# A hybrid decoder layer: another order for the instructions of phase 1

**Profiler page.** One profiled execution on the slowest core, in us unless ns is written; L12 is line 12 of the kernel. 1 busy time (PEld: TensorE's weight loads), 2 busy tenths in 40 slices (PEclk: granted clock), 3 DMA queues, 4 the chain that ended last, 5 costly groups with the idle time before them and its releaser, 6 DMA issues. The chain is left out here.

```text
span 3175.8 us, 76075 instructions; the slowest of 8 cores (3158.9 to 3175.9 us)
## 1 busy us (share of the span) xinstructions
PE 2770.5 (87%) x26151; PEld 1804.3 (57%) x26151; DVE 1642.2 (52%) x3846; ACT 2298.5 (72%) x3398; POOL 674.8 (21%) x830
## 2 busy tenths in 40 slices
PE   6777777787828999999899999599999999999998
PEld 3344443443416666666666666366666666666665
DVE  2777676777723242312111113267667666766665
ACT  2887888888738999989999999455555555555554
POOL 0424343333400010111111001022222222222222
PEclk9888888889958999999999999799999999999999
DMA  9322221211153333344320213201211111111100
GB/s 283 107 83 75 78 89 60 85 62 57 44 94 98 90 86 78 108 119 130 87 58 11 46 36 104 81 25 40 71 38 38 38 38 38 48 64 38 38 15 28
DMA packets 156226, 222.59 MB, mean 70 GB/s; under 512 B 11344, under 2 KB 120528, under 8 KB 154512
## 3 DMA queue, kind: packets, MB, share of 16 engines
q1 hardware_dynamic: 149056, 208.33, 22.9%
q0 software_dynamic: 4352, 8.46, 0.9%
q10 hardware_dynamic: 2448, 0.94, 0.1%
HBM read 165.14 MB, written 52.58 MB: 69 GB/s over the span
## 5 line engine op out<-in xcount | busy, mean ns | idle before, releaser
L1228 ACT ACTIVATE PP<-SB 128x1024 bf16<-128x1024 f32 (+1 forms) x1104 | 1008.9, 1101 | 62.0 <-PE SB L1169 46.9
L1575 ACT ACTIVATE ACC<-PU,FCB,FCW 128x256 f32<-128x256 f32 x704 | 395.5, 564 | 519.1 <-PE PU L1484 517.5
L1484 PE MATMUL PU<-HT,WUP 128*128 128x258 bf16 x5632 | 718.3, 274 | 13.6 <-DVE ACC L1657 6.8
L1484 PEld LDWEIGHTS PU<-HT,WUP 128*128 128x128 bf16 x5632 | 537.4, 98 | 209.9 <-issue 60.9
L1169 PE MATMUL SB<-HEAD 96*128 96x256 bf16 x4096 | 642.8, 277 | 8.2 <-issue 8.2
L1652 DVE SCALAR_TENSOR_TENSOR ACC<-PU,FCW,ACC 128x256 f32<-128x256 f32 x704 | 339.5, 483 | 353.6 <-ACT ACC L1575 353.1
L1202 PE MATMUL OB<-HEAD,PP 128*128 128x65 bf16 x8576 | 451.4, 195 | 43.9 <-issue 11.9
L1202 PEld LDWEIGHTS OB<-HEAD,PP 128*128 128x128 bf16 x8576 | 361.5, 98 | 202.0 <-issue 186.8
L1729 POOL TENSOR_TENSOR ACTT<-ACC 128x256 bf16<-128x256 f32 x352 | 256.3, 728 | 855.8 <-ACT ACC L1579 853.4
L1255 DVE RECIPROCAL RD<-OB 128x2 f32<-128x2 f32 x128 | 21.8, 170 | 662.5 <-PE OB L1202 662.2
L1169 PEld LDWEIGHTS SB<-HEAD 96*128 96x128 bf16 x4096 | 330.4, 98 | 39.3 <-issue 6.5
(11 more groups left out here) (200 smaller groups left out, 3114.9 us busy)
## 6 DMA issues: line engine op xcount, KB each, us to landing
X<-xs SPq DMA_DIRECT2D x16, 2048.0 KB, 10.9
STG<-w_up SPq DMA_DIRECT2D x22, 1024.0 KB, 5.5
STG<-w_ada SPq DMA_DIRECT2D x16, 1024.0 KB, 7.3
XD<-xs SPq DMA_DIRECT2D x16, 1024.0 KB, 5.7
out<-XD SPq DMA_DIRECT2D x16, 1024.0 KB, 5.0
STG<-w_down SPq DMA_DIRECT2D x11, 1024.0 KB, 5.2
GT<-w_in SPq DMA_DIRECT2D x8, 1024.0 KB, 16.2
KT_s<-KT SPq DMA_DIRECT2D x16, 512.0 KB, 2.9
```

Of the source, the lines that this page charges most:

```text
L1228: e.activation(out=PP[n % 4][:, 0:w], in_=SB[n % 3][:, 0:w], func=AF.Exp, scale=0.125).then_inc(p_ok, 1)
L1484: ins = e.matmul(PU[n % 3][:, 0:258], lhsT=WUP[:, kc, lo:lo + 128], rhs=HT3[q % 2][:, kc, :], start=kc == 0, stop=kc == 7)
L1575: e.activation(out=ACC[k % 3][:, half, :], in_=PU[n % 3][:, 0:256], func=AF.Identity, scale=FCW[:, mm, 0:1], bias=FCB[:, mm:mm + 1]).then_ ...
```

**Starting point.**

| what | value |
| --- | --- |
| time, median of 3 runs | 3184.91 us (3180.24 to 3187.44) |
| the profiled execution: time, span | 3178.16 us, 3175.9 us |
| spans of the 8 cores | 3158.9 to 3175.9 us |
| busy over the whole span: PE, ACT, DVE, POOL | 87%, 72%, 52%, 21% |
| one pair of phase 1 (first V matmul at 249.78 us, the next pair's at 300.33 us) | 50.6 us |
| granted TensorE clock from 260 to 400 us | 0.87 |

**Computes.**

```python
def rmsnorm(x, g):
    y = x * lax.rsqrt(jnp.mean(x * x, axis=-1, keepdims=True) + EPS)
    return y * g
...
h = rmsnorm(x, norm1_g) * (1.0 + sc1) + sh1
z = h @ w_in                       # 1024 -> 2560
q, k, v, xr, gr = split(z)
q = rmsnorm(q per head of 64); k = rmsnorm(k per head of 64)
attn = moba_attention(q, k, v)     # blocks of 256, a query sees its own block and 3 chosen by q . mean(k)
xr = causal_dwconv(xr, lru_conv_w, lru_conv_b)          # width 4
r = sigmoid(xr @ w_a + b_a); i = sigmoid(xr @ w_x + b_x)
log_a = -8 * r * softplus(-lam); a = exp(log_a)
u = sqrt(-expm1(2 * log_a)) * (i * xr)
h_t = a_t * h_(t-1) + u_t          # scan over the sequence
lru = h * gelu(gr)
mix = concat([rmsnorm(lru), rmsnorm(attn)])
x = x + g1 * (mix @ w_out)
...                                # the channel sub-layer: up, conv 3, SiLU gate, down
```

**Change tried.** Only orders change: the same operations run on the same operands and the same engines.

- ScalarE: `root` is split; its Ln stands behind the first key square and its Exp behind the first key's Exp. The four `stats` are made a pair further ahead (for p + 2 in place of p + 1) and stand from the last X eviction on, among the V and R banks. The four `norm` of the next pair stand one behind each key or query chain.
- VectorE: `choose` of a pair moves from ahead of that pair's GELU to the start of the next pair, behind the first half of `input_gate`; the second half, which needs the root, is now `gate_root`, behind the first `knorm`. Scans stand one place later.
- TensorE: `choice_tr` moves from behind the first `ksum` to behind the first Q bank, and `rsum` from ahead of the last X bank to behind it.

```diff
--- before.py
+++ after.py
@@ -403,8 +403,6 @@
                         feat("K", p, 0, 512, k_mm, True)
                         feat("K", p, 1, 512, k_mm)
                         ksum(p, 0)
-                        if p >= 1:
-                            choice_tr(p - 1, 256)
                         cast_by(p, 2)
                         feat("K", p, 2, 512, k_mm)
                         ksum(p, 1)
@@ -412,6 +410,8 @@
                         ksum(p, 2)
                         cast_by(p, 3)
                         feat_own("Q", p, 0, 0, q_mm)
+                        if p >= 1:
+                            choice_tr(p - 1, 256)
                         ksum(p, 3)
                         cast_by(p, 4)
                         feat_own("Q", p, 1, 0, q_mm)
@@ -422,9 +422,9 @@
                         feat("X", p, 1, 1536, x_mm)
                         cast_by(p, 6)
                         feat("X", p, 2, 1536, x_mm)
+                        feat("X", p, 3, 1536, x_mm)
                         if p >= 1:
                             rsum(p - 1, 256)
-                        feat("X", p, 3, 1536, x_mm)
                         if p + 1 < NP:
                             hn_round(p + 1, 0)
                         cast_by(p, 8)
@@ -570,9 +570,12 @@
                             e.wait_ge(sc_ok, 4 * p)
                         e.activation(out=I[:, c, :], in_=bank("I", p, c)[:], func=AF.Tanh, scale=0.5, bias=HBX[:, c:c + 1]).then_inc(i_ev, 1)
 
-                    def root(p):
+                    def root_ln(p):
                         e.wait_ge(a2_ok, 4 * p + 4)
-                        a.need(a.put(e.activation(out=R[:], in_=R[:], func=AF.Ln, scale=-0.25, bias=0.25)))
+                        a.put(e.activation(out=R[:], in_=R[:], func=AF.Ln, scale=-0.25, bias=0.25))
+
+                    def root_exp(p):
+                        a.need(a.n)
                         e.activation(out=R[:], in_=R[:], func=AF.Exp, scale=0.5).then_inc(om_ok, 1)
 
                     def ysquare(p, n):
@@ -642,59 +645,62 @@
                             norm(1, 2)
                             norm(1, 3)
                         else:
-                            root(p - 1)
-                            if nxt:
-                                stats(p + 1, 0)
                             ksquare(p, 0)
-                            if nxt:
-                                stats(p + 1, 1)
+                            root_ln(p - 1)
                             ksquare(p, 1)
                             kln(p, 0)
+                            kexp(p, 0)
+                            root_exp(p - 1)
                             if nxt:
-                                stats(p + 1, 2)
-                            kexp(p, 0)
+                                rstd(p + 1)
                             ksquare(p, 2)
                             kln(p, 1)
+                            kexp(p, 1)
                             if nxt:
-                                stats(p + 1, 3)
-                            kexp(p, 1)
+                                norm(p + 1, 0)
                             ksquare(p, 3)
                             kln(p, 2)
+                            kexp(p, 2)
                             if nxt:
-                                rstd(p + 1)
-                            kexp(p, 2)
+                                norm(p + 1, 1)
                             qsquare(p, 0)
                             kln(p, 3)
+                            kexp(p, 3)
                             if nxt:
-                                norm(p + 1, 0)
-                            kexp(p, 3)
+                                norm(p + 1, 2)
                             qsquare(p, 1)
                             qln(p, 0)
-                            if nxt:
-                                norm(p + 1, 1)
                             qexp(p, 0)
                             xevac(p, 0)
                             qln(p, 1)
-                            ysquare(p - 1, 256)
                             qexp(p, 1)
-                            xevac(p, 1)
-                            if nxt:
-                                norm(p + 1, 2)
-                            xevac(p, 2)
                             if nxt:
                                 norm(p + 1, 3)
+                            xevac(p, 1)
+                            ysquare(p - 1, 256)
+                            xevac(p, 2)
+                            xevac(p, 3)
+                        more = p + 2 < NP
+                        if more:
+                            stats(p + 2, 0)
+                        if p >= 1:
                             yrstd(p - 1, 256)
-                            xevac(p, 3)
                         vevac(p, 0)
+                        if more:
+                            stats(p + 2, 1)
                         vevac(p, 1)
                         rtanh(p, 0)
                         rtanh(p, 1)
                         vevac(p, 2)
+                        if more:
+                            stats(p + 2, 2)
                         aexp(p, 0)
                         aexp(p, 1)
                         rtanh(p, 2)
                         vevac(p, 3)
                         rtanh(p, 3)
+                        if more:
+                            stats(p + 2, 3)
                         aexp(p, 2)
                         aexp(p, 3)
                         gsquare(p, 0)
@@ -706,7 +712,8 @@
                         itanh(p, 3)
                         gtanh(p, 1)
 
-                    root(NP - 1)
+                    root_ln(NP - 1)
+                    root_exp(NP - 1)
                     e.wait_ge(q_mm, 2 * NP + 1)
                     e.wait_ge(qs_mm, 2 * NP)
                     e.activation(out=KSQ[0][:, 0:4 * NH], in_=RING[0][:, 0:4 * NH], func=AF.Square).then_inc(qsq_ok, 1)
@@ -794,6 +801,8 @@
                         e.wait_ge(i_ev, 4 * p + 4)
                         e.wait_ge(xc_ok, 4 * p + 4)
                         e.scalar_tensor_tensor(out=I[:], in0=I[:], scalar=1.0, in1=XC[:], op0=ALU.add, op1=ALU.mult).then_inc(ix_ok, 1)
+
+                    def gate_root(p):
                         e.wait_ge(om_ok, p + 1)
                         e.wait_ge(ix_ok, p + 1)
                         e.tensor_tensor(out=I[:], in0=I[:], in1=R[:], op=ALU.mult).then_inc(u_ok, 1)
@@ -886,18 +895,29 @@
                         nxt = p + 1 < NP
                         if p >= 1:
                             input_gate(p - 1)
-                        for c in range(4):
-                            knorm(p, c)
-                            if p == 0 and c >= 2:
-                                cast(c + 2)
-                            if c == 1 and p >= 1:
-                                choice_evac(p - 1, 256)
-                            if p >= 1:
-                                scan(p - 1, c)
-                        qnorm(p, 0)
-                        if p >= 1:
+                            choose(p - 1, 256)
+                            knorm(p, 0)
+                            gate_root(p - 1)
+                            knorm(p, 1)
+                            scan(p - 1, 0)
+                            knorm(p, 2)
+                            scan(p - 1, 1)
+                            choice_evac(p - 1, 256)
+                            knorm(p, 3)
+                            scan(p - 1, 2)
+                            qnorm(p, 0)
+                            scan(p - 1, 3)
+                            qnorm(p, 1)
                             mixed(p - 1)
-                        qnorm(p, 1)
+                        else:
+                            knorm(0, 0)
+                            knorm(0, 1)
+                            knorm(0, 2)
+                            cast(4)
+                            knorm(0, 3)
+                            cast(5)
+                            qnorm(0, 0)
+                            qnorm(0, 1)
                         conv2(p, 0)
                         if p == 0:
                             cast(6)
@@ -912,7 +932,6 @@
                         if nxt:
                             ht_evac(p + 1, 1)
                             ht_evac(p + 1, 2)
-                        choose(p, 256)
                         garg(p, 0)
                         if nxt:
                             ht_evac(p + 1, 3)
```

**After the run.** The kernel now needs 1.2% less time.

The changed kernel took 3151.17 us (median of 5 executions, 3143.26 to 3326.03) against 3184.59 us: the ratio is 0.9882, 95% interval 0.9865 to 0.9899. By the ratio that is 37.6 us less, 32 to 43 by the interval; 54 us were forecast. In a second round on another occasion the ratio was 0.9884 (0.9864 to 0.9904).

A forecast was written before the change was run, and what follows sets the result against it. Phase 1 was taken as bound by waits between TensorE and ScalarE, with a floor of 41.6 us of ScalarE work a pair. About 3.6 us less a pair over 15 pairs gave 54 us: 3131 us, range 3098 to 3162.

The forecast's parts named there:

- a ring: Phase 1: bounded by waits between TensorE and ScalarE, not by any engine's work; some 9 us of each pair are ScalarE's waits.
- The choice no longer ahead of the GELU: VectorE, ahead of the GELU argument: without the block choice there, that chain should come about 1.8 us sooner.
- the sum: Phase 1, ScalarE's new order laid end to end with traced durations: 46 to 48 us a pair, about 3.6 us less.
- The first key square free of the root: Head of a pair: the first key square no longer waits for the root, the second still does; no separate size given.
- The transposes stop waiting: TensorE's first transposes: rows all scaled before the X banks are emptied, ending a wait put at 3.1 us a pair.
- The statistics go where ScalarE waited: Four sets leave the key chains, where ScalarE sets the pace, for the V banks, where it waited 3.7 us a pair.
- the low clock: TensorE in phase 1: should lose fewer matmuls to the low clock after a wait; no size given.
- The rival, statistics delaying the banks behind them by 1 us each: V and R banks; with block choice delaying key norms, 1.5 us lost a pair, about 3207 us; slower by over 0.2%: 0.06.

**Why the prediction was right in direction, and too high in size.**

The forecast was 3131 us, 54 us faster, with the measured time inside its range; the kernel became 37.6 us faster (ratio 0.9882, 0.9865 to 0.9899).

**The main cause of the gain.** Phase 1 is a ring in which TensorE waits for ScalarE and VectorE in each pair, and the changed order makes a pair 2.5 us shorter on average, 15 times. Two things went: a wait of TensorE of 2.7 us ahead of the first transposes, with two V banks behind it that took 5.30 us in every pair and take 3.62 now, and about 1 us of the 3.5 us at the third I gate. What the third, the earlier key square, gave was mostly waited for again among the key sums, and one new wait of 3.2 us took part of the gain back. In sum TensorE's waits did not shrink: it is idle 12.6 us of a pair in place of 11.5. Its running time fell, from 39.7 to 35.6 us for the same matmuls, as the granted clock rose from 0.88 to 0.99.

The gain needs three parts at once. With the block choice alone put back ahead of the GELU the kernel took 1.0002 of the time before; with the row scalings alone put back, 1.0008; with the statistics alone put back among the key chains, 1.0010. Each part, undone alone, takes back all of the 37 us, so such worths can't be added up. In all three the granted clock fell again, to 0.92, 0.88 and 0.92. How much is the order alone and how much the clock is separated only in part: in pairs with their TensorE banks at full clock, the choice put back cost 1.4 us against the changed kernel's pairs of 47.7 us, and the statistics 2.4 (there one K bank was slow, in time otherwise waited); for the scalings there is no such pair. The split root and TensorE's own two moves were not put back alone, so their share is not known.

**The choice no longer ahead of the GELU: forecast 1.8 us a pair sooner.** Right place, and near in size: 1.4 us by the pairs at full clock. TensorE's wait at the third I gate fell from 3.5 to 2.6 us, and with the choice put back it was 2.9 to 3.6 us again. What the sum lacked is the clock behind that wait: with the choice put back the two K banks took 4.7 to 6.4 us in 12 of 14 pairs in place of 3.61, so that putting it back cost 37 us where 15 times 1.8 is 27. The forecast named the clock but gave it no figure. In the kernel before, the same two banks were slow as well (6.2 us at a granted clock of 0.50), but that cost only 0.2 us a pair, as TensorE waited there for the root anyway: the pairs with fast K banks took 50.9 to 51.0 us, most of the others 51.2.

**The first key square free of the root.** Right that it comes sooner, 3.0 us behind the pair's halo copy in place of 8.8. But TensorE's wait went to the later key sums, 3.8 us a pair where the wait for the square had been 2.8, and behind the key and query chains 0.9 us of the lead were left.

**The transposes stop waiting: forecast 3.1 us a pair.** Right that the wait went, and needed: with the scalings put back it was 2.7 us again and the gain was gone. The 3.1 was a wrong reading, 21.5 us divided by seven pairs; the row has eight waits, the longest 2.7 us. The two V banks behind the wait gave another 1.7 us, which had no term.

**The statistics go where ScalarE waited.** Right: with them among the key chains again, the second query's Exp came 3.4 us later in each pair.

**The step that failed is the sum: 46 to 48 us, 3.6 us less for a pair, by laying ScalarE's new order end to end.** The average pair is 48.4 us, 2.5 us less than 50.9. ScalarE's order isn't all of the ring. TensorE reached the V banks 4.7 to 5.5 us sooner, but the third R gate only 2.8 us sooner, because that gate waits for VectorE's convolution and GpSimd's cast. It is a new wait of 3.2 us. The convolution's second half takes 6.5 us where its six steps need 4.4, since one of them stands beside GpSimd's product of the mixed rows, 2.8 us long, and stretches from 0.74 to 2.85 us. With that product moved behind the casts the half took 4.4 us, the wait fell to 1.1 us, and the kernel took 0.9810 of the time before (0.9783 to 0.9836): 3121 us. The stretched step was there in the kernel before as well (2.84 us at most); there it was hidden, as TensorE came to the gate late.

**The clock behind the new wait.** In seven of the nine pairs where the last V bank ran at full clock (1.89 us) the pair was 47.7 us, 3.5 us less than before, nearly what was forecast; where it took about 3.5 us, 49.0 to 49.6 us. The forecast had the low clock only as something that would be won back. That the time still came inside the range is in part luck: the unseen wait at the third R gate took back part of what the faster banks, without a figure in the sum, had given.

**The rival, statistics delaying the banks behind them by 1 us each.** It didn't turn the result. Moving the fourth set out of the way cut the wait at the third I gate from 2.6 us to between 1.0 and 1.6 in its trace, and pairs with an equally slow last V bank were 0.6 to 1.1 us shorter, but its one comparable time, 3137 us, can't tell a gain. It stays open.

That one step of VectorE waits for a whole instruction of GpSimd is what the Trainium skill describes (SBUF — State Buffer, SBUF: two separate sides): the two engines share one pair of SBUF ports under an exclusive lock, and the loser blocks for the other's full instruction. The trace agrees: 2.85 us for a step of 0.74 us beside a product of 2.78 us. The changed kernel's trace also has the short GELU step (0.42 us) at 1.17 us, when it ran beside GpSimd's squares.

**What to carry to other kernels.**

Where three engines wait for one another around a ring, lay out all of them, not the busiest alone: when one chain is shortened, the next wait to bind is one that the old profile shows as hidden, here a convolution that ran beside GpSimd. Judge a part by taking it out of the finished change, and expect the parts' worths to overlap. And price a wait of TensorE with the matmuls behind it: here a wait of 3.6 in place of 2.6 us came with two K banks of 5.3 in place of 3.6 us. A slow bank counts only where TensorE would not have waited anyway: 1.7 us a pair at the last V bank, 0.2 at the K banks of the kernel before.

**What the runs showed of the hardware that was not expected.**

- How often the low clock came behind a wait of TensorE, by its length (the first two K banks at the head of a pair, 98 pairs of seven traces; fast is 3.6 us, slow 4.7 us and more): slow in none of 26 pairs behind waits of 1.0 to 1.6 us, in 1 of 14 behind 1.7 to 2.6, in 15 of 19 behind 2.8 to 3.2, in 20 of 24 behind 3.5 to 4.0, in all 15 behind 4.4 to 4.8. But the wait alone doesn't decide it: behind the same 3.2 us the last V bank was slow in 5, 9, 12 and 14 of 14 pairs of four traces, and behind 2.7 us at the transposes the V banks were slow in all 28 pairs of two. That a low clock is the state to which TensorE returns when it isn't kept busy is what the Trainium skill says (TensorE: Matmul & The Clock Gate, What's actually happening); the rows agree.
- The same kernel ran pairs of 47.7 us and of 49.6 us in one execution, with the same instructions in the same order, by the clock of one bank of eight matmuls.
- One 2.8 us instruction of GpSimd stretched one VectorE step from 0.74 to 2.85 us, while the short tree of additions beside the other half of the convolution left its six steps at 4.3 us.
